# Hybrid attention: one step at a time on the whole TensorE array, against pairs of steps on half arrays

## The diff under test

Two steps form a pair; eight pairs replace sixteen steps. The scores of a head use only the 64 rows of the array that hold its columns, the outputs of a head only its 64 columns, and the two heads of a step alternate; the keys' zero padding goes away, and of the values only the used columns are read. One set of small statistics and one pair of copies serve two steps. Scores of one head lie in one PSUM bank for both steps. In an iteration TensorE issues the scores of a pair, one gate tile, the transposes of the first step of the pair before, the outputs of the pair before that, a gate tile, and the transposes of the second step; the first two pairs have four and three gate tiles at once. VectorE takes the four maxima of a pair and then scales the pair before. ScalarE copies the outputs of the pair before last, then does exponentials and the copy of transposes for each step in turn.

```diff
@@ -191,9 +193,9 @@
                 piece(j - lag)
 
 
-def gate_tiles_at(i):
-
-    return 2 if i < 4 else 1 if i <= H_STEPS else 0
+def gate_tiles_at(pair):
+
+    return (4, 0, 0) if pair == 0 else (3, 0, 0) if pair == 1 else (1, 1, 0) if pair < H_PAIRS else (1, 1, 1)
 
 
 def add_waits(eng, sem, pos, k=0):
...
@@ -338,12 +340,11 @@
         CP = 2 + S
         cx = arena[:, 24 * S:24 * S + 2 * CP].rearrange("p (n s) -> p n s", s=CP)
         qh = tiles3(27, 5)
-        kzH = tiles3(32, 2)
+        kH = tiles(32)
         vzH = tiles(34, 2).rearrange("p (h t s) -> p h t s", h=2, s=P)
         vtH = tiles(36)
-        smH = tiles3(36, 3)
+        smH = tuple(tiles(at) for at in (36, 37, 38, 15))
         out_raw = tiles(41)
-        smH3 = tuple(tiles(36 + n) for n in range(3))
         pTH = tiles3(39, 2)
         rsH, dsq = tiles(37), tiles(38)
         sq8 = tuple(tiles(at) for at in (20, 21, 22, 23, 21, 13, 14, 15))
...
@@ -426,10 +427,24 @@
 
             return (4 * g.mod(2) + at) % 8
 
-        def h_scores(g, j, h, w):
-
-
-            return ps[:, h_bank(g, 4 + j % 2), h * w:(h + 1) * w]
+        def h_scores(g, s, h, w):
+
+
+            return ps[:, h_bank(g, 4 + h), 256 * s:256 * s + w]
+
+        def h_width(n):
+
+            return P if n == 0 else 2 * P
+
+        def h_steps(pair):
+
+
+            return [(s, 2 * (pair % 2) + s) for s in range(2)]
+
+        def h_stat(pair, kind):
+
+            at = 20 * (pair % 2) + 4 * H_STATS.index(kind)
+            return col[:, at:at + 4]
 
@@ -437,7 +452,7 @@
 
         def h_out(g):
             base = h_bank(g, 7) * S
-            return psf[:, base:base + P]
+            return psf[:, base:base + 2 * P]
 
         def a_window(i):
 
...
@@ -1335,64 +1350,63 @@
                         if half:
                             op.then_inc(w_hi, 1)
 
-                def exp_heads(j, a):
-                    w = P if j % 4 == 0 else 2 * P
-                    act.wait_ge(att_m, a.value(1))
-                    b = 8 * (j % 2)
-                    act_f(col[:, b + 16 + 4:b + 16 + 6], col[:, b + 16 + 6:b + 16 + 8], ACT.Exp)
+                a = c.take("att", H_STEPS)
+
+                def exps(pair, s, n):
+                    if s == 0:
+                        act.wait_ge(att_m, (a + 2 * pair).value(2))
+                        act_f(h_stat(pair, "sink"), h_stat(pair, "gap"), ACT.Exp)
+                    w = h_width(n)
                     for h in range(2):
-                        op = act_f(smH[:, j % 3, h * w:(h + 1) * w], smH[:, j % 3, h * w:(h + 1) * w], ACT.Exp,
-                                   scale=H_SCALE, bias=col[:, b + 16 + h:b + 17 + h],
-                                   accum_out=col[:, b + 18 + h:b + 19 + h])
+                        at = slice(2 * s + h, 2 * s + h + 1)
+                        p = smH[(2 * pair + s) % 4][:, h * w:(h + 1) * w]
+                        op = act_f(p, p, ACT.Exp, scale=H_SCALE, bias=h_stat(pair, "less")[:, at],
+                                   accum_out=h_stat(pair, "sum")[:, at])
                     op.then_inc(att_e, 1)
-
-                a = c.take("att", H_STEPS)
 
                 def turned(j):
                     w = 2 * P if j % 4 == 0 else 4 * P
                     act.wait_ge(att_t, (a + j).value(1))
                     act_f(pTH[:, j % 2, 0:w], h_turned(gate, 0, w), ACT.Copy).then_inc(att_c, 1)
 
-                def high(j):
-                    act.wait_ge(att_o, (a + j).value(1))
-                    at = slice((j % 4) * P, (j % 4 + 1) * P)
-                    if j >= 4:
-                        act.wait_ge(low_done, hl.times(H_STEPS).value(j - 3))
-                    act_f(out_raw[:, at], h_out(gate), ACT.Copy).then_inc(att_out, 1)
+                def high(pair):
+                    act.wait_ge(att_o, (a + 2 * pair).value(2))
+                    at = slice(2 * (pair % 2) * P, 2 * (pair % 2) * P + 2 * P)
+                    if pair >= 2:
+                        act.wait_ge(low_done, hl.times(H_STEPS).value(2 * pair - 2))
+                    act_f(out_raw[:, at], h_out(gate), ACT.Copy).then_inc(att_out, 2)
                     act.drain()
-                    act_f(MH[:, 2 + j // 4, at], out_raw[:, at], ACT.Copy).then_inc(att_h, 1)
+                    act_f(MH[:, 2 + pair // 2, at], out_raw[:, at], ACT.Copy).then_inc(att_h, 2)
 
                 def raw_gates(first):
                     for t in (first, first + 1):
                         act_f(sg[:, t, :], bank(gate, t), ACT.Copy).then_inc(acc_free[gate.mod(2)], 1)
 
-                for i in range(H_STEPS + 3):
-                    if 2 <= i < H_STEPS + 2:
-                        turned(i - 2)
-                    late = i >= H_STEPS - 3
-                    if i >= 3 and not late:
-                        high(i - 3)
-                    if i < H_STEPS:
-                        exp_heads(i, a + i)
-                    if late:
-                        high(i - 3)
-                    if i == H_STEPS + 1:
+                for pair in range(H_PAIRS + 2):
+                    if pair >= 2:
+                        high(pair - 2)
+                    for k, n in h_steps(pair):
+                        if pair < H_PAIRS:
+                            exps(pair, k, n)
+                        if 1 <= pair <= H_PAIRS:
+                            turned(2 * pair - 2 + k)
+                    if pair == H_PAIRS:
                         wait_used(act, s + 3)
                         raw_gates(0)
                         raw_gates(2)
-                    if i == 0:
+                    if pair == 0:
                         high_part(s + SLOTS)
-                    if i == 1:
                         less_high_part(s + SLOTS)
-                    if i == 2:
+                    if pair == 1:
                         for t in range(2):
                             write_high(MH[:, 6 + t, :], hfH[:, t, :], p + (2 + t))
-                    for n, at in ((1, 5), (2, 10)):
-                        if i == at:
+                    for n, at in ((1, 2), (2, 6)):
+                        if pair == at:
                             act.wait_ge(w_load[(s + (SLOTS + n)).mod(SLOTS)], (s + (SLOTS + n)).div(SLOTS).times(16).value(16))
                             act.wait_ge(w_used, (s + (SLOTS + n)).value(1))
-                        if at <= i < at + 4:
-                            gate_slab(n, i >= at + 2, (i - at) % 2)
+                        if at <= pair < at + 2:
+                            for half in range(2):
+                                gate_slab(n, pair > at, half)
                 high_parts(s + (SLOTS + 3), 1)
                 act.drain()
                 for t in range(4):
...
@@ -2103,56 +2117,60 @@
                         mm(bank(g, t), lpar[:, L_MIX + t * P:L_MIX + (t + 1) * P], pooled[:, t, :], start=True, stop=True)\
                             .then_inc(mix_done, 1)
 
-                def score(j):
-                    t, n = j // 4, j % 4
-                    keys = slice(0, P) if n == 0 else slice((n - 1) * P, (n + 1) * P)
-                    w = P if n == 0 else 2 * P
-                    if j == 0:
+                def scores(pair):
+                    t = pair // 2
+                    if pair == 0:
                         pe.wait_ge(qh_done, hl.times(5).value(5))
                         pe.wait_ge(mix_taken, hl.times(2).value(2))
-                    if j == 2:
-                        pe.wait_ge(att_m, a.value(1))
-                    for h in range(2):
-                        op = mm(h_scores(gate, j, h, w), qh[:, t, n * P:(n + 1) * P], kzH[:, h, keys],
-                                start=True, stop=True)
-                    op.then_inc(att_s, 1)
-
-                def blocks(j):
-                    return 2 if j % 4 == 0 else 4
+                    else:
+                        pe.wait_ge(att_m, (a + 2 * pair).value(0))
+                    for s, n in h_steps(pair):
+                        keys = slice(max(n - 1, 0) * P, (n + 1) * P)
+                        for h in range(2):
+                            rows = slice(64 * h, 64 * h + 64)
+                            op = mm(h_scores(gate, s, h, h_width(n)), qh[rows, t, n * P:(n + 1) * P], kH[rows, keys],
+                                    start=True, stop=True)
+                    op.then_inc(att_s, 2)
 
                 def transpose(j):
                     if j > 0:
                         pe.wait_ge(att_c, (a + j).value(0))
                     pe.wait_ge(att_n, (a + j).value(1))
-                    for b in range(blocks(j)):
-                        op = nc.tensor.transpose(h_turned(gate, b * P, P), smH3[j % 3][:, b * P:(b + 1) * P], ident)
+                    for b in range(2 if j % 4 == 0 else 4):
+                        op = nc.tensor.transpose(h_turned(gate, b * P, P), smH[j % 4][:, b * P:(b + 1) * P], ident)
                     op.then_inc(att_t, 1)
 
-                def output(j):
-                    n = j % 4
```

(155 more changed lines are left out.)

## The computation

```python
def sliding_window_gqa_sinks(q, k, v, sinks):
    B, S, _, D = q.shape                       # D = HEAD_DIM = 64
    nb = S // WINDOW                           # 4 blocks of 128 positions
    qb = q.reshape(B, nb, WINDOW, N_KV_HEADS, GROUP, D)
    ...
    kcat = jnp.concatenate([jnp.pad(kb[:, :-1], pad), kb], axis=2)
    vcat = jnp.concatenate([jnp.pad(vb[:, :-1], pad), vb], axis=2)
    scores = jnp.einsum('bnqhgd,bnkhd->bnhgqk', qb, kcat).astype(jnp.float32)
    scores = scores * (HEAD_DIM ** -0.5)
    ...
    band = (j > i) & (j <= i + WINDOW)
    ...
    probs = jax.nn.softmax(jnp.concatenate([scores, sink], axis=-1), axis=-1)[..., :-1]
    out = jnp.einsum('bnhgqk,bnkhd->bnqhgd', probs.astype(v.dtype), vcat)
    return out.reshape(B, S, N_Q_HEADS * D)

def hybrid_layer(x, ...):
    ...
    gates = jax.nn.sigmoid(gate_logits).reshape(B, S, N_BRANCHES, D_MODEL)
    merged = (gates[:, :, 0] * jnp.einsum('bsc,cd->bsd', o_a, w_branch_a)
              + gates[:, :, 1] * jnp.einsum('bsc,cd->bsd', o_b, w_branch_b)
              + gates[:, :, 2] * jnp.einsum('bsc,cd->bsd', o_c, w_branch_c))
    ...
```

## Baseline

| | before |
|---|---|
| time, median of 3 runs | 2805.62 us (2803.07 to 2809.05) |
| the profiled execution's own time | 2806.11 us |
| its span | 2804.3 us |
| TensorE matmul (PE) busy | 2785.4 us, 99% |
| TensorE weight load (PEld) busy | 2436.0 us, 87% |
| VectorE (DVE) busy | 1698.9 us, 61% |
| ScalarE (ACT) busy | 1760.6 us, 63% |
| GpSimd (POOL) busy | 408.3 us, 15% |
| chain that ended last, by engine | PE 98%, ACT 1%, DVE 1% |
| granted clock of TensorE | 0.999 of full |

### Its profile

The page is one execution under the profiler, slowest core; times in us unless marked ns, Lnnn a source line. Parts: engine busy times, 40 slices in busy tenths (PEclk is TensorE's granted clock), DMA queues, the critical chain, the costliest instruction groups (busy, mean ns, idle before and its releaser), DMA issues.

```text
span 2804.3 us, 42771 instructions
## 1 busy us (share of the span) xinstructions
PE 2785.4 (99%) x15770; PEld 2436.0 (87%) x15770; DVE 1698.9 (61%) x3003; ACT 1760.6 (63%) x2565; POOL 408.3 (15%) x472
## 2 busy tenths in 40 slices
PE   9999999999999999999999999999999999999999
PEld 7989889889998688899988898799988889789997
DVE  6654637354553773644547675678848766657864
ACT  7666767566655774565656755666656765566664
POOL 1111111111111001111111111111111011111110
PEclk9999999999999999999999999999999999999999
DMA  9766768688888327888886688788887578798885
GB/s 249 165 151 146 170 134 176 143 198 188 191 185 199 78 59 178 183 192 189 191 191 147 143 191 192 176 179 191 197 194 173 119 171 186 174 199 182 193 195 114
DMA packets 137038, 481.66 MB, mean 172 GB/s; under 512 B 15344, under 2 KB 15600, under 8 KB 136720
## 3 DMA queue, kind: packets, MB, share of 16 engines
q0 software_dynamic: 67296, 227.77, 46.3%
q1 hardware_dynamic: 68688, 249.59, 30.2%
q10 hardware_dynamic: 864, 1.72, 0.2%
HBM read 476.92 MB, written 2.10 MB: 171 GB/s over the span
## 4 chain that ended last, share of the span: by engine, by line
PE 98%; ACT 1%; DVE 1%; issue 0%; DVEq 0%; ACTq 0%
PE ps L1513 49%; PE ps L1689 24%; PE ps L1532 5%; PE ps L1965 3%; PE ps L2036 3%; PE ps L2091 2%; PE ps L1632 1%; PE ps L1902 1%; PE ps L2138 1%; PE ps L2116 1%; PE ps L1487 1%; PE ps L1809 1%; PE ps L1593 1%; PE ps L1615 0%; PE ps L1891 0%; PE ps L1590 0%
## 5 line engine op out<-in xcount | busy, mean ns | idle before, releaser
L573 ACT ACTIVATE wh<-raw 128x1024 fp32r<-128x1024 f32 (+2 forms) x461 | 455.5, 988 | 570.2 <-PE ps L1513 431.6
L556 POOL DMA_DIRECT2D wl<-weights x465 | 406.4, 874 | 2361.2 <-ACT wl L578 2301.4
L578 ACT ACTIVATE wl<-raw 128x1024 fp32r<-128x1024 f32 (+2 forms) x461 | 450.8, 978 | 0.0
L1513 PE MATMUL ps<-HH,wh 128*128 128x512 f32 x1088 | 427.2, 393 | 1.5 <-issue 1.3
L1513 PE MATMUL ps<-HH,wl 128*128 128x512 f32 x1088 | 423.8, 390 | 0.0
L1513 PE MATMUL ps<-HL,wh 128*128 128x512 f32 x1088 | 423.6, 389 | 0.0
L1513 PE MATMUL ps<-MH,wh 128*128 128x512 f32 x928 | 362.4, 390 | 2.9 <-issue 2.2
L1513 PE MATMUL ps<-MH,wl 128*128 128x512 f32 x928 | 361.2, 389 | 0.0
L1513 PE MATMUL ps<-ML,wh 128*128 128x512 f32 x928 | 361.1, 389 | 0.0
L1513 PEld LDWEIGHTS ps<-HH,wh 128*128 128x128 f32 x1088 | 204.3, 188 | 45.9 <-issue 4.0
L1513 PEld LDWEIGHTS ps<-HH,wl 128*128 128x128 f32 x1088 | 204.2, 188 | 43.0
(11 more groups left out here) (452 smaller groups left out, 5673.7 us busy)
## 6 DMA issues: line engine op xcount, KB each, us to landing
raw<-weights SPq DMA_DIRECT2D x468, 512.0 KB, 5.1
wl<-weights POOLq DMA_DIRECT2D x329, 512.0 KB, 7.9
wl<-weights POOLq DMA_DIRECT2D x136, 384.0 KB, 6.6
XT<-x SPq DMA_DIRECT2D x4, 512.0 KB, 8.3
arena<-tables POOLq DMA_DIRECT2D x1, 1024.0 KB, 11.0
out<-XT SPq DMA_DIRECT2D x1, 768.0 KB, 3.3
out<-XT SPq DMA_DIRECT2D x3, 256.0 KB, 2.4
arena<-table_h ACTq DMA_DIRECT2D x1, 640.0 KB, 5.9
```

The source lines that it names most:

```text
L556: pool.dma_start(wl[:, n, first:], weights[slab][:, first:], accum_op=ALU.add).then_inc(w_lo[n], 16)
L573: act_f(wh[:, n, at:w], raw[:, n, at:w], ACT.Copy)
L578: act_f(wl[:, n, at:w], raw[:, n, at:w], ACT.Identity, scale=-1.0).then_inc(w_hi, 1)
L1513: op = mm(bank(g, t), w[:, slot, at:at + P], x[:, first + kt, :], start=(kt == 0 and w is wh and x is xh), stop=(kt == n_k - 1 and w is wl ...
```

## A guess before measuring

TensorE was taken as the bound, busy 99% of the span. Full pairs at 8.9 us against 5.2, less early gains plus the tail, gave some 21 us a layer, 42 in all: forecast 2845 us, range 2818 to 2868.

## Timing with the edit

New time over old: 1.0194, so slower.

The changed kernel takes 2859.77 us (median of 5 runs, 2858.99 to 2861.61), the kernel before 2805.51 us beside it: a ratio of 1.0194, 95% interval 1.018 to 1.0208. It is slower by 54 us.

What follows compares the result with a forecast made beforehand.

Steps and rivals of the forecast that it cites:

- TensorE bounds the kernel: Whole kernel: TensorE busy for 99% of the span, so what counts is how long it is given work back to back.
- the first transposes stand behind maxima, small operations and scaling: Hybrid attention, each pair: normalisation queues on VectorE behind the next pair's maxima; 3.4 us, of which a gate tile hides 0.7.
- the second transposes stand behind output copies, exponentials and the first copy: Hybrid attention, each pair: they need ScalarE's copy of the first transposes, queued late; 2.8 us with signals, hidden for 0.7.
- a full pair takes 8.9 us: Hybrid attention: scores, outputs, both transposes and their delays make 8.9 us a pair, against 5.2 before for two steps.
- The 21 us a layer: Hybrid attention: loss from six full pairs, less what the first two gain, plus the tail; some 21 us in each layer.
- the forecast of 2845 us: Whole kernel: predicted time after the change, slower than before; chance of slower 0.88, the same 0.04, faster 0.08.
- Its own sum: Both attention layers together: some 21 us lost in each, 42 us in all.
- heads that don't overlap: Hybrid attention: case in which the two heads' half-array passes do not run together; some 2862 us, no separate chance given.
- the overlap of the heads: Hybrid attention: half-array passes of two heads run together, saving some 0.6 us of scores and 0.6 of outputs a pair.
- the strongest way to the other side: Hybrid attention: second copy and scaling are ready early, only the heads' overlap shows; 2787 us; chance of faster 0.08.
- nothing downstream has slack: After the two layers' attention: nothing there can return the loss of 42 us in all.

## Review

### Why the prediction was right in kind, and which terms were off

The main cause of the measured 54 us: in the new order two stages stand in the iteration of the stage that they need, where the kernel before had a whole step between them. The transposes of a pair follow its scaling by VectorE within one iteration, and its second transposes follow ScalarE's copy of the first; each of the two also stands behind other work in its engine's queue. So TensorE waits twice in nearly every iteration, 40 us in all (25.0 for VectorE's scaling, 15.2 for ScalarE's copy), and its granted clock falls to 0.79 and 0.86 in the two layers' attention. With all half arrays and pairs kept, one more iteration between the stages, one copy of ScalarE's moved up and the gate's tiles spread to suit, the kernel took 2807.4 us beside 2805.8 before the change. With the order kept and whole arrays instead, it took 2880.8 us. So the order is the loss, and the half arrays are a gain.

- **That TensorE bounds the kernel, and that it counts how long it is given work back to back: right.** It was idle for 0.3 us of 47.1 in the attention before, and the loss arose as idle time and slow clock there.
- **That the first transposes stand behind maxima, small operations and scaling, 3.4 us, of which a tile hides 0.7: right, slightly high.** At full clock the distance from the tile behind the scores to the transposes was 2.98 us (2264.41 to 2267.39): 0.97 for the tile with its way through the pipeline, 2.02 of wait. Moving the scaling ahead of the maxima took the wait for VectorE from 25.0 to 3.8 us and the time to 2835.1 us.
- **That the second transposes stand behind output copies, exponentials and the first copy, 2.8 us: right, slightly high.** From the tile behind the outputs to these transposes it was 2.44 us (2268.76 to 2271.20), 1.49 of them a wait.
- **That a full pair takes 8.9 us: nearly, by terms whose errors cancel in part.** The terms as written add up to 8.8, and their 0.9 for scores and 0.9 for outputs stand for a larger gain from the overlap (1.7 us a pair) than the 1.2 named beside them. At full clock they measured 1.06 for the scores (0.9 forecast), 2.98 (3.4), 0.34 for the first transposes (0.4), 1.03 for the outputs (0.9), 2.44 (2.8) and 0.59 for the second transposes (0.4), 8.44 in all, 3.51 of it waits. The 21 us a layer that were added up from it were too low against the measured 26.3 and 24.3.
- **The term that was left out: the clock.** The sum held TensorE at full speed. The granted clock was 0.79 in the first layer's attention and 0.86 in the second's, against 1.00 before. With VectorE's scaling and ScalarE's copies both first, TensorE was busy with the same work for 44.0 us at a clock of 0.97; here it was 54.1 and 50.6. So the lower clock added some 17 us of busy time in the two layers (10.1 and 6.6), an estimate. Not all of that is length: in one iteration that ran partly at the lower level TensorE was busy for 1.63 us more (6.57 against 4.94) and the iteration was 0.97 longer (9.41 against 8.44), as the waits shrank. If that share held throughout, the clock cost some 10 us, an estimate again.
- **That the forecast of 2845 us was 15 us low has more than one part.** Its own sum, 42 us on 2805.6, comes to 2847.6. The attention of the two layers grew by 50.6, 8.6 us more than that sum, near the 10 that the clock is estimated to have cost; no run separates the two. Some 3.7 us arose outside it (2.4 in the profiled span) and were not followed. The range to 2868 us held the time, but its upper part stood for heads that don't overlap and not for a slow clock; that it was wide enough for the missing term is luck in part.
- **That the overlap of the heads saves 1.2 us a pair, about 10 us a layer: too high.** The half arrays are a gain: eight output passes went from 0.90 to 0.58 us. But the instructions on either side of them took about 0.1 us more each, which the sum left out. With one more iteration between the stages, two pairs without a wait took 8.85 us, where four steps before took 10.47 (1533.77 to 1544.24): 0.8 us a pair. TensorE's busy time in the first layer's attention fell there from 46.8 to 40.7 us, 6.1 and not 10.
- **That the strongest way to the other side is 2787 us, when only the overlap shows: not reached even without the stall.** The kernel with one more iteration between the stages had the overlap and no waits in the middle, and took 2807.4 us, since filling and emptying a pipeline of pairs left TensorE idle for 4.7 us in each layer's attention.
- **That nothing downstream has slack to return the loss: right.** Of 53.0 us in the span, 50.6 arose in the two layers' attention, and nothing was made up behind them.

Swapping one queue's order moved the wait instead of removing it: with the scaling first TensorE waited 23.6 us for ScalarE and 3.8 for VectorE; with ScalarE's copies first as well, 6.5 and 22.7; the times were 2835.1 and 2833.9 us. What took the waits away was one more iteration between the stages, together with the two smaller moves named above; the distance costs two more buffers for the probabilities and two for the transposed ones.

### What to carry to other kernels

In a software pipeline over several in-order engines, write down for every stage in which iteration its input is made and at which place of that engine's queue: a consumer in the same iteration as its producer waits for all that stands ahead of the producer in its queue, and coarser steps (pairs) put more there: four maxima ahead of the scaling here, where there were two. Before merging steps, check that the stages stay a whole merged step apart and pay for it with buffers, and count the longer filling and emptying. When an order makes TensorE wait again and again (here twice in 8.4 us, 0.6 to 3.3 us each), add the slow clock to the sum: here it is estimated at some 10 of the 54 us.

### What the hardware showed that I had not expected

- Two heads that alternate on half arrays take little longer than one did on the whole: 16 output passes of 128 columns in 1.03 us (2267.73 to 2268.76), where eight on the whole array took 0.90. The Trainium skill, page "TensorE: Matmul & The Clock Gate", section "The mechanism", describes such overlap of small matmuls in one array; the trace agrees in kind. No run had half-array passes of one head alone, so that they overlap is read from the time and not shown apart from it.
- Where whole-array and half-array work alternate, the neighbours of the half-array passes grow by about 0.1 us each: four transposes from 0.44 to 0.53, four score passes from 0.67 to 0.78.
- The clock doesn't follow the idle share alone. In the first layer's attention it was 0.91 with TensorE idle for 23% of it (13.84 of 59.43 us), with VectorE's scaling first, and 0.97 with 26% (15.11 of 59.09), with ScalarE's copies first as well. Nor is it fixed by the order: the second layer has the same instructions, and showed 0.94 in both of these kernels; in the changed kernel it was 0.79 and 0.86, and with one more iteration between the stages 1.00 and 0.96. What decides stays open. That half arrays are not needed for the fall is shown: on whole arrays with the same order it was 0.86, and with half-array outputs and no waits 1.00.
